# Another order of the weight granules between the kv granules of a hybrid decoder layer

**Profiler page.** How to read it: one execution, slowest core, us unless ns; L and a number is a source line. 1 busy time by engine, 2 the same in 40 slices (tenths; PEclk the granted TensorE clock), 3 DMA queues, 4 the chain that set the end, 5 groups by cost and what they waited for, 6 DMA issues and landing times.

```text
span 928.8 us, 9891 instructions; the slowest of 8 cores (919.8 to 928.8 us)
## 1 busy us (share of the span) xinstructions
PE 785.1 (85%) x3884; PEld 624.6 (67%) x3884; DVE 694.4 (75%) x555; ACT 583.9 (63%) x469; POOL 85.5 (9%) x61
## 2 busy tenths in 40 slices
PE   4898999998999999489999899977777777767775
PEld 3677888777786778378987787655555555445554
DVE  4869743367666887699896699977787877777875
ACT  5854433354656765776676689776766666666674
POOL 0123004000000039910000000000000000000000
PEclk9999999999999999989999999999999999999998
DMA  8876475878887986698999899999999999999992
GB/s 273 289 249 224 149 223 190 261 254 269 274 315 217 344 301 227 229 308 308 323 346 354 280 340 344 350 329 348 348 344 327 345 343 348 336 341 344 343 340 120
DMA packets 38782, 273.96 MB, mean 295 GB/s; under 512 B 4432, under 2 KB 4944, under 8 KB 5712
## 3 DMA queue, kind: packets, MB, share of 16 engines
q1 hardware_dynamic: 37440, 271.14, 85.9%
q10 hardware_dynamic: 1296, 2.18, 0.8%
HBM read 272.78 MB, written 0.52 MB: 294 GB/s over the span
## 4 chain that ended last, share of the span: by engine, by line
DMA 39%; PE 35%; DVE 12%; ACT 6%; POOL 5%; issue 2%; SPq 1%; ACTq 0%; POOLq 0%
DMA raw<-w_out 15%; DVE lo L910 8%; DMA raw<-w_up 7%; DMA raw<-w_gt 7%; DMA raw<-w_kv 6%; PE banks L484 6%; PE banks L508 6%; ACT hi L729 5%; PE banks L510 5%; PE banks L509 5%; PE banks L485 5%; DMA raw<-w_merge 2%; PE banks L521 2%; POOL sqm_one L1170 2%; POOL sqm_sum L1173 2%
## 5 line engine op out<-in xcount | busy, mean ns | idle before, releaser
L910 DVE TENSOR_TENSOR lo<-raw,hi 128x2048 fp32r<-128x2048 f32 (+1 forms) x257 | 576.3, 2260 | 182.0 <-ACT hi L729 180.8
L729 ACT ACTIVATE hi<-raw 128x2048 fp32r<-128x2048 f32 (+1 forms) x257 | 472.7, 1852 | 232.6 <-PE banks L510 47.2
L484 PE MATMUL banks<-hi,st_b 128*128 128x512 f32 x416 | 170.5, 410 | 50.5 <-DVE lo L910 37.3
L485 PE MATMUL banks<-lo,st_b 128*128 128x512 f32 x416 | 164.0, 394 | 0.0
L484 PEld LDWEIGHTS banks<-hi,st_b 128*128 128x128 f32 x416 | 78.5, 189 | 86.9 <-issue 65.1
L484 PE MATMUL banks<-hi,ff_st 128*128 128x512 f32 x176 | 72.7, 413 | 35.7 <-DVE lo L910 18.2
L508 PE MATMUL banks<-h_hi,hi 128*128 128x512 f32 x192 | 77.2, 402 | 23.5 <-DVE h_lo L914 13.7
L484 PE MATMUL banks<-hi,st_a 128*128 128x512 f32 x208 | 84.9, 408 | 5.0 <-DVE lo L910 4.5
L485 PEld LDWEIGHTS banks<-lo,st_b 128*128 128x128 f32 x416 | 78.8, 189 | 14.0
L485 PE MATMUL banks<-lo,st_a 128*128 128x512 f32 x208 | 82.1, 395 | 0.0
L510 PE MATMUL banks<-h_hi,lo 128*128 128x512 f32 x192 | 76.5, 398 | 0.0
(11 more groups left out here) (199 smaller groups left out, 856.5 us busy)
## 6 DMA issues: line engine op xcount, KB each, us to landing
raw<-w_gt SPq DMA_DIRECT2D x44, 1024.0 KB, 32.0
raw<-w_up SPq DMA_DIRECT2D x44, 1024.0 KB, 32.4
raw<-w_out SPq DMA_DIRECT2D x44, 1024.0 KB, 33.7
raw<-w_merge SPq DMA_DIRECT2D x32, 1024.0 KB, 10.0
raw<-w_mix SPq DMA_DIRECT2D x16, 1024.0 KB, 11.5
raw<-w_kv SPq DMA_DIRECT2D x12, 1024.0 KB, 7.8
raw<-w_v SPq DMA_DIRECT2D x8, 1024.0 KB, 9.1
raw<-w_q SPq DMA_DIRECT2D x8, 1024.0 KB, 8.9
```

What stands on the lines that cost most here:

```text
L484: pe.matmul(acc((name, j)), st, w_hi[:, 512 * i:512 * i + 512], start=k == 0, stop=False)
L485: mm = pe.matmul(acc((name, j)), st, w_lo[:, 512 * i:512 * i + 512], start=False, stop=k == kn - 1)
L729: act.activation(hi[i % HI_SLOTS][:, part], raw[SLOT[s]][:, part], ACT.Copy).then_inc(hi_done, 1)
L910: dve.tensor_tensor(lo[SLOT[s]][:, part], raw[SLOT[s]][:, part], hi[i % HI_SLOTS][:, part].bitcast(F32), ALU.subtract).then_inc(lo_done, 1)
```

**Timings so far.**

| what | value |
|---|---|
| time, median of 3 runs (lowest to highest) | 938.2 us (937.53 to 966.75) |
| the profiled execution's own time | 930.59 us |
| its span on the slowest core | 928.8 us |
| TensorE (PE) busy, share of the span | 785.1 us, 85% |
| VectorE (DVE) busy | 694.4 us, 75% |
| ScalarE (ACT) busy | 583.9 us, 63% |
| PE busy from 69.00 to 102.66 us, granted clock | 31.01 of 33.66 us, 0.95 |
| PE busy from 102.66 to 145.00 us, granted clock | 42.34 of 42.34 us, 1.00 |
| PE busy from 145.00 to 272.20 us, granted clock | 118.27 of 127.20 us, 0.99 |

**Task.**

```python
h = rmsnorm(x, norm_mix_g[l])
proj = h @ w_in[l]
q, kv, nsa_g, u, v, merge_g = jnp.split(proj, split_points, axis=-1)
...
kc = compress_blocks(kv[:, :, 0], cmp_pe_k[l], cmp_k_w1[l], cmp_k_b1[l], cmp_k_w2[l])
vc = compress_blocks(kv[:, :, 1], cmp_pe_v[l], cmp_v_w1[l], cmp_v_b1[l], cmp_v_w2[l])
...
o_a = nsa_attention(q, kc, vc, kv[:, :, 2], kv[:, :, 3], kv[:, :, 4], kv[:, :, 5], nsa_gates)
o_b = spatial_gating(jax.nn.gelu(u), jax.nn.gelu(v), sgu_ln_g[l], sgu_ln_b[l], sgu_ws[l], sgu_b[l])
merged = g[:, :, 0] * (o_a @ w_proj_a[l]) + g[:, :, 1] * (o_b @ w_proj_b[l])
x = x + merged @ w_mix_out[l]
# cross-attention over mem, then SwiGLU, then a final rmsnorm
```

**Change tried.** The order between the kv granules.

The same granules are used; only the places of those between kv granules 2 and 11 differ. Runs of 2, 2, 4, 2 (raw), 4, 6 (two raw), 6, 5 and 5 become nine runs of 4; the raw granules share their runs with two u granules each.

```diff
-    g = kv[:2] + v + kv[2:3] + q[:2] + kv[3:4] + q[2:4] + kv[4:5] + q[4:] + kv[5:6] + raw[:2] + kv[6:7] + u[:4]
-    g += kv[7:8] + raw[2:] + u[4:] + kv[8:9] + merge[16:22] + kv[9:10] + merge[22:27] + kv[10:11] + merge[27:] + kv[11:]
+    g = kv[:2] + v + kv[2:3] + q[:4] + kv[3:4] + q[4:] + kv[4:5] + raw[:2] + u[:2] + kv[5:6] + u[2:6] + kv[6:7] + raw[2:] + u[6:]
+    g += kv[7:8] + merge[16:20] + kv[8:9] + merge[20:24] + kv[9:10] + merge[24:28] + kv[10:11] + merge[28:] + kv[11:]
```

**Estimate beforehand.** TensorE was taken to set the pace, so only its idle times count: +6 +3.5 +4.4 −9.0 = +5 us, a little coming back, gives 942 us; 8 in 10 between 935 and 948, within 2% at 0.95.

**Effect.** Slower: a run takes 0.91% more time than it did.

| | before | new order |
|---|---|---|
| time, median (us) | 939.06 | 946.62 |
| time, lowest (us) | 934.58 | 944.21 |
| ratio, new to before | | 1.0091, interval 1.0081 to 1.0100 |
| span of the profiled execution (us) | 928.8 | 944.3 |

The new order is slower by 0.9%: some 8.5 us by the ratio, 7.6 us between the medians.

The account below looks back on a forecast made before the run.

Parts of the forecast that it names:

- the last term, the half clock: End of the sum: a little of the +5 us comes back as some half-clock matmuls go; no size given.
- That no work was removed and only TensorE's idle times in this stretch count: From the second kv granule read to the last: granules only move, so the sum of TensorE's idle times decides.
- That runs of four would wait less for loads in all: Waits after kv granules 5 and 8, 2.2 us assumed for each: about 4.4 us replace 9.0 before the attention stage.
- The run behind kv granule 2: Run after the third kv granule grows to four; VectorE's bank reads delay its granules: 6 us lost.
- The forecast end of this run, 108.5 us: The kv granule behind the run of four ends near 108.5 us instead of 102.7.
- The gating behind the copy: Spatial gating waits for ScalarE's copy of the last value turn, behind rounding kv granule 8: about 3.5 us idle TensorE.
- the half-clock matmuls after the 3.2 us wait: Matmuls after the old kernel's 3.2 us wait inside its run of six; their going gives a little back.
- the case for the slower end (958 us): TensorE returns at half clock, some 2 us at each of five new waits; gating waits for more than one copy.
- the rival: Follow-up runs: runs of four cost the time through the five-slot ring; both places moved stays above before, 941 us or more.

**Why the prediction had the sign and the places right and the sum too small.**

The main cause, stated outright: the new order is slower (946.62 against 939.06 us, ratio 1.0091) because two pieces of work whose places follow from the order of granules lost the kv granule that had hidden them. VectorE's read of kv granule 2's bank now stands before the subtraction for the fourth granule of a run, and ScalarE's copy of the last turned values stands behind a rounding that waits for a load, in the very step in which the spatial gating needs it. With both moved, on one chip, the new order took 934.91 us, against 944.16 us unchanged and 938.09 us for the old order.

The prediction added up TensorE's idle time: 6 and 3.5 us lost at these two places, waits of 4.4 us for loads in place of 9.0, in all +5, and from that 942 us. The idle time came nearly so: in the stretch from kv granule 2 to kv granule 11 it grew from 9.0 to 13.9 us (mean of eight cores; the kernel before was traced in an execution 7.5 us faster than its median). What failed is the last term, the half clock: "a little" was to come back, and instead the same matmuls took 5.5 us longer.

- That no work was removed and only TensorE's idle times in this stretch count: the first half held, both kernels have 3884 matmuls. The second did not, by the 5.5 us just told. Behind the last kv granule the kernels take nearly the same (644.2 us before, 645.4 and 647.7 us in two executions of the new order, mean of eight cores), so little is lost later and nothing given back; where these 1.2 and 3.5 us come from is not shown.
- That runs of four would wait less for loads in all: held. It was put at 4.4 us of waits for 9.0, a gain of 4.6. Outside the two new places the stretch got shorter by 3.4 us, and the idle time in it fell from about 7.3 to 3.9 us (mean of eight cores). Kv granules 6 and 9 came late, as forecast, each for a load that could start only as the kv granule before it ended. On the slowest core TensorE stood still 2.6 us in front of kv granule 6, at sums whose copy ScalarE makes behind the rounding of that granule, and 3.7 us at kv granule 9, rather than 2.2 us each as assumed, with half clock behind both. The kv granules 10 and 11 did not wait; a sixth slot is in use by then.
- The run behind kv granule 2, put at 6 us: the mechanism held, the size was 7.5 (mean of eight cores; 39.7 against 32.2 us for the same work), of which 5.2 are idle time. On the slowest core the fourth q granule waited 5.6 us and then took 3.75 us instead of about 2. Kv granule 3 behind it took 12.0 us instead of 10.9 at full clock, but it had taken 12.6 on the slowest core of the kernel before, so that loss is not new. The forecast end of this run, 108.5 us, does not come out of the trace as it stands: from VectorE's last subtraction for it, at 96.3 us, it comes to 107.2 us with a kv granule at full clock and to 108.9 with the 12.6; measured was 109.9 us, so part of the 6 was luck. Reading the bank later (with the turn earlier in both) brought the stretch from 39.8 to 35.2 us and the time down by 3.2 us.
- The gating behind the copy, put at 3.5 us: here the sum missed most. The idle time was as forecast, 3.4 us on the slowest core. But from the end of kv granule 7 to the start of kv granule 8 that core took 19.6 us, and with the turn one step earlier the slowest core took 11.1: a cost of 8.5 us, of which 5.1 is work at half clock. The gating's matmuls took 2.07 and 3.31 us instead of 0.86 and 1.73, the merge granule behind it 3.76 us instead of 2.08. Over the eight cores the mean cost was 6.3 us, half of it idle time (3.1), and moving the turn took 6.0 us off the time.
- "A little comes back because the half-clock matmuls after the 3.2 us wait go": this is the step that failed. They went at that place, but more half-clock matmuls came at up to four others, in the mean of the cores 5.5 us more than before. Half clock behind the new waits was thought of: it was put, at 2 us for each wait, only into the case for the slower end (958 us). Adding it at the two new places of the sum would have given 942 + 2 x 2 = 946 us, near the 946.62 measured but partly by luck, for on the slowest core the half clock cost 5.1 us at the gating alone.

The granted clock shows it: 0.74 in the stretch of the gating, where the engine had stood still for 3.4 us, and 0.57 in the 4 us from the start of kv granule 6, in front of which it had stood still for 2.6 us; in the kernel before it was 1.00 from 102.66 to 145.00 us, where the engine never waited. The Trainium skill, page "TensorE: Matmul & The Clock Gate", section "HAM oscillation — how this bites in real kernels", describes the same thing for matmuls that wait for loads: the engine comes back throttled, and the cost of the transition is paid at each such wait instead of once. The trace agrees for the long waits: matmuls of 512 columns start 0.43 us apart after those of 5.6, 3.4 and 3.7 us, and 0.23 us apart in the stretch without a wait. Not every wait was paid for so: with the turn moved, one core waited 3.0 us at kv granule 9 and went on at 0.23 us.

That runs of four in themselves cost the time was the rival; it would have left the time up with both places moved, and the ratio to before was then 0.9958 (0.9931 to 0.9985). What stays open is how much the two remaining waits behind loads, at kv granules 6 and 9, would give with another slot before the gating; that was not tried.

**What to carry to other kernels.**

When steps are fixed as offsets from places in a stream, a change of the stream's order moves all of them: list for each one what hides it, and look above all for a short copy that stands, in an engine's own order, behind an instruction that waits for a load. Price a wait of TensorE as idle time plus the work after it at half clock: here 3.4 us of idle time cost 8.5 us on the slowest core, and 3.1 us cost 6.3 in the mean of the eight. A regular order can still win, here only after the dependent places had been set again for it: 1.0084 of the old time became 0.9958.

**What the runs showed of the hardware.**

The loss after a wait depends on the core, though all run the same program. In the unchanged new order, traced beside the kernels with the places moved, the time from kv granule 7 to kv granule 8 was a mean of 17.4 us over the cores, 13.6 on one and 19.9 on the slowest. The wait for the copy was 2.2 us on the first, and its matmuls went on 0.23 us apart; it was 4.0 us on the other, which then worked at half clock for some 9 us. The spans go with this, though other waits differ too: 926.8 and 931.1 us on the two cores whose wait was 2.4 us or less, 942.0 us on the core with the 4.0 us.

A second chip held one die at a mean granted clock of 0.933 to 0.938 in each of the three profiles taken there and took 8 us more for the kernel before (946.31 against 938.09 us).
